# Modulation sums as row products on VectorE, neighbourhood bias added in the maximum pass

## What was changed

The pairs are gone from PE. The weights of groups 1 to 8 are laid out on the host with one output value a partition: tile t is 128 output values x 1024 inputs, 512 KB, and there are 128 tiles. `c` and `c_ctx`, each spread over 128 partitions (`c_rows`, 1 MB), are loaded once and passed through Silu by ACT. DVE then makes 128 values with one instruction: the product of the tile with the row, summed along the row into one column of `mods` (`tensor_tensor_reduce`, the product itself goes to `std_all` and is not used). Tiles whose values only the latent tokens need take one such sum, the others two: 224 sums in all.

The regions are three now: groups 1 to 3 in `ffn0` (48 tiles, 96 sums), 4 and 5 in `ffn1` (32 tiles, 64 sums), 6 to 8 in `ffn2` (48 tiles, 64 sums). A region's tiles are spread evenly over steps 4 to 66 of its 68 units (`step_of_tile`), and each tile is loaded into slot 2 or 3 in turn, behind the tile two before it. PE's and ACT's loops in the FFNs are loops again; DVE and SP are unrolled in three FFNs instead of two.

In the window softmax PE's bias matmul is gone. DVE adds the bias while it takes the maximum: one `tensor_tensor_reduce` writes bias minus scores back to the score bank and the minimum of it to `neg_max`; the exponential has scale -1. The bias is padded to 512 columns (4 MB).

```diff
+REGIONS = (("up0", "down0"), ("up1", "down1"), ("up2", "down2"))
+REGION_GROUPS = ((1, 2, 3), (4, 5), (6, 7, 8))
+MOD_TILES = 16 * (N_ADA - 1)
+MOD_FIRST, MOD_LAST = 4, 66
...
+def step_of_tile(t):
+    tiles = next(region_tiles(r) for r in range(len(REGIONS)) if t in region_tiles(r))
+    return MOD_FIRST + (t - tiles[0]) * (MOD_LAST - MOD_FIRST) // (len(tiles) - 1)
...
 def load_order():
...
+            due = [(t, 6 if t < tiles[2] else step_of_tile(t - 2) + 6) for t in tiles]
         for j in range(n):
-            q = at + j
-            if r is not None and q >= 6 and (q - 6) % STRIDE == 0:
-                order.append(("pair", 8 + r * REGION_PAIRS + (q - 6) // STRIDE))
+            order += [("mod", t) for t, q in due if q == at + j]
             order.append((name, j))
...
-        if name == "pair":
-            slots = (2, 3)
+        if name == "mod":
+            slots = (2 + j % 2,)
...
+    def by_column(w):
+        a = w.transpose(0, 2, 1).reshape(-1, P, D)
+        return np.ascontiguousarray(a[16:])
...
+    bias = np.concatenate([bias, np.zeros_like(bias)], 3)
...
-                        items.append(([(0, 512, q[half, t2, q0:q0 + P], k[half, t2, :]), (0, SEQ, ident, bias)],
-                                      512, None, [v[:, kt, 64 * h:64 * h + 64] for kt in range(4)]))
+                        items.append(([(0, 512, q[half, t2, q0:q0 + P], k[half, t2, :])], 512, bias, [v[:, kt, 64 * h:64 * h + 64] for kt in range(4)]))
...
+        def load_tile(sp, t):
+            unit_waits(sp, "mod", t)
+            slot = PLAN["mod", t][0]
+            sp.dma_start(raw[slot], dram["w_mod"][t]).then_inc(raw_loaded[slot], 16)
...
+            sp.dma_start(cond_rows[:, :, :].rearrange("p s k -> p (s k)"), dram["c_rows"]).then_inc(S("cond_rows_in"), 16)
...
-                    pool.dma_start(W(A_BIAS, 4096), dram["bias"].rearrange("p a b c -> p (a b c)")).then_inc(S("bias_in"), 16)
+                    pool.dma_start(W(A_BIAS, 8192), dram["bias"].rearrange("p a b c -> p (a b c)")).then_inc(S("bias_in"), 16)
...
+                if stage == "up0":
+                    act.wait_ge(S("cond_rows_in"), 16)
+                    for v in range(2):
+                        ins = act.activation(cond_rows[:, v], cond_rows[:, v], ACT.Silu)
+                    ins.then_inc(S("cond_rows_ready"), 1)
...
-            def copy_modulations(n):
-                act.wait_ge(pairs_done, 8 * n)
...
-                    if isinstance(i, int) and group_after(stage, i * bs + j - 2) is not None:
-                        take_modulations(group_after(stage, i * bs + j - 2))
+                    if stage in POSITION:
+                        for t in tiles_after(stage, i * bs + j):
+                            sum_columns(t)
...
+                    elif kind == "window":
+                        if t == 0:
+                            dve.wait_ge(S("bias_in"), 16)
+                        src = score_bank(kind, t)[:, 0:cols]
+                        dve.tensor_tensor_reduce(src, src, mask, -1.0, -NEG, ALU.add, ALU.min, neg_max(n0 + t))\
+                            .then_inc(S("max_ready"), 1)
...
+            def sum_columns(t):
+                slot, loads, _ = PLAN["mod", t]
+                dve.wait_ge(raw_loaded[slot], loads * 16)
+                if t:
+                    dve.wait_ge(tiles_done, t)
+                else:
+                    dve.wait_ge(S("cond_rows_ready"), 1)
+                for v in range(tile_vectors(t)):
+                    if v:
+                        link(ins)
+                    ins = dve.tensor_tensor_reduce(std_all[:, :], raw[slot], cond_rows[:, v], 1.0, 0.0, ALU.mult, ALU.add,
+                                                   mods[:, 16 + t, v:v + 1])
+                ins.then_inc(tiles_done, 1)
+                if t % 16 == 15:
+                    take_modulations(t // 16 + 1)
...
             def take_modulations(n):
-                dve.wait_ge(S("ada_turned"), n)
-                src = pair[0][:, 1].rearrange("p (c g r) -> p g c r", c=4, g=4)[:, :, :, 0:2]
+                dve.wait_ge(tiles_done, 16 * n)
                 dst = mods[:, 16 * n:16 * n + 16, :]
-                dve.tensor_copy(dst.rearrange("p (g c) s -> p g c s", g=4), src).then_inc(S("mods_copied"), 1)
...
-            def sum_modulations(p):
...
-                for g in range(4):
-                    at = 2 * UNIT + 512 * g
-                    ins = pe.matmul(pair[0][32 * g:32 * g + 2, 0], cond[:, k, 0:2], raw_all[:, at:at + 512], start=k == 0, stop=k == 7)
-                ins.then_inc(pairs_done, 1)
```

More of the change, by code:

```diff
@@ L67, with region_tiles, tiles_after, tile_vectors @@
 N_ADA = 2 * 9 * D // 2048
[L68 to L71, removed]
+REGIONS = (("up0", "down0"), ("up1", "down1"), ("up2", "down2"))
+REGION_GROUPS = ((1, 2, 3), (4, 5), (6, 7, 8))
 POSITION = {name: (r, COUNT[region[0]] if name == region[1] else 0) for r, region in enumerate(REGIONS) for name in region}
-def pair_after(stage, j):
-    if stage not in POSITION:
-        return None
-    r, at = POSITION[stage]
[L80 to L87, removed]
+MOD_TILES = 16 * (N_ADA - 1)
+MOD_FIRST, MOD_LAST = 4, 66
+def region_tiles(r):
+    groups = REGION_GROUPS[r]
+    return range(16 * (groups[0] - 1), 16 * groups[-1])
+def step_of_tile(t):
+    tiles = next(region_tiles(r) for r in range(len(REGIONS)) if t in region_tiles(r))
+    return MOD_FIRST + (t - tiles[0]) * (MOD_LAST - MOD_FIRST) // (len(tiles) - 1)
+def tiles_after(stage, j):
+    r, at = POSITION[stage]
+    return [t for t in region_tiles(r) if step_of_tile(t) == at + j]
+def tile_vectors(t):
+    layer, at = divmod(t + 16, N_MOD * KT)
+    return 1 if layer == 1 and at >= 5 * KT else 2
 def load_order():
@@ L94, in load_order @@
         r, at = POSITION.get(name, (None, 0))
+        due = []
+        if r is not None:
+            tiles = region_tiles(r)
+            due = [(t, 6 if t < tiles[2] else step_of_tile(t - 2) + 6) for t in tiles]
         for j in range(n):
-            q = at + j
-            if r is not None and q >= 6 and (q - 6) % STRIDE == 0:
-                order.append(("pair", 8 + r * REGION_PAIRS + (q - 6) // STRIDE))
+            order += [("mod", t) for t, q in due if q == at + j]
             order.append((name, j))
-        if r is not None and at:
-            order += [("pair", 8 + r * REGION_PAIRS + m) for m in range((at + n - 7) // STRIDE + 1, REGION_PAIRS)]
+        if at:
+            order += [("mod", t) for t, q in due if q >= at + n]
     return order
@@ L115, in load_plan @@
             holder[q] = (name, j)
-        if name != "pair":
-            loads[slots[0]] += 1
+        loads[slots[0]] += 1
         plan[name, j] = (slots[0], loads[slots[0]], waits)
@@ L297, in chunk_maker @@
     out["ada"] = by_group(f["ada_w"])
+    out["mod"] = by_column(f["ada_w"])
     return out
@@ L325, in host_inputs @@
     out.update(host_constants())
+    out.update(c_rows=np.concatenate([rows(f["c"][0]), rows(f["c_ctx"])], 1))
     out.update(params=np.concatenate([params[n] for n, _ in PARAMS], 1), x_t=x, bias=bias,
@@ L1059, in load_region @@
             for name, j in load_order():
-                if name == "pair" and 0 <= j - 8 - r * REGION_PAIRS < REGION_PAIRS:
-                    load_pair(sp, j)
+                if name == "mod" and j in region_tiles(r):
+                    load_tile(sp, j)
                 elif name in REGIONS[r] and (name, j) not in [("up0", u) for u in range(4)]:
@@ L1085, in _ @@
                     load_unit(sp, "up0", 0, j)
+            sp.dma_start(cond_rows[:, :, :].rearrange("p s k -> p (s k)"), dram["c_rows"]).then_inc(S("cond_rows_in"), 16)
             for ph in phases:
-                if ph in ("ffn0", "ffn1"):
+                if ph in ("ffn0", "ffn1", "ffn2"):
                     load_region(sp, int(ph[3]))
@@ L1206, in ffn_turn @@
                     act.activation(gbuf[j][:, 0:cols], lin[:, g, 0:cols], ACT.Silu).then_inc(lin_read[g], 1)
-                    for unit in (4 * i + g - 1, 4 * i + g):
-                        if stage in POSITION and group_after(stage, unit) is not None:
-                            copy_modulations(group_after(stage, unit))
             def ffn(stage, cols):
-                if stage in POSITION:
-                    for i in range(COUNT[stage] // 4):
-                        ffn_turn(stage, cols, i)
-                    return
+                if stage == "up0":
[3 more added lines that the diff above has]
+                    ins.then_inc(S("cond_rows_ready"), 1)
                 if stage in WIDE_FROM:
@@ L2205, in panels @@
                     first_group(stage, cols, norm_of, beside)
-                    for j in range(FIRST_GROUP):
-                        modulations_after(stage, j)
                     if between:
@@ L2212, in panels @@
                     first = 1
-                unrolled = GATES_FIRST // 2 if stage == "exp_up" else n if stage in POSITION or behind or n - first == 1 else first
```

(13 more changed lines are left out.)

71 lines of the change are left out of this document (22 added, 49 removed).

## The computation

```python
mod_l = (silu(c) @ ada_w[layer] + ada_b[layer])      # 9 vectors of 1024 a layer; mod_c the same from c_ctx
h = rmsnorm(x, g) * (1 + scale) + shift              # shift, scale, gate come from mod
x = x + 0.5 * gate * ((silu(h @ w_gate) * (h @ w_up)) @ w_down)        # half_ffn, twice a layer
s_win = q @ k_window * scale + bias                  # neighbourhood attention, layer 0
p = softmax(concat([s_win, s_ctx]))
```

## Baseline

| | us |
|---|---|
| median of three runs | 2578.88 |
| lowest and highest of them | 2577.39, 2583.35 |
| the profiled execution, its own time | 2582.78 |
| its span in the trace | 2581.0 |
| mean granted TensorE clock, share of full speed | 0.988 |
| PE busy | 2511.1 |
| DVE busy | 1537.3 |
| ACT busy | 589.0 |

### One profiled run, no edit

One profiled execution on the slowest core, in us unless ns is written; L12 is line 12 of the kernel. 1 busy time (PEld: TensorE's weight loads), 2 busy tenths in 40 slices (PEclk: granted clock), 3 DMA queues, 4 the chain that ended last, 5 costly groups with the idle time before them and its releaser, 6 DMA issues.

```text
span 2581.0 us, 36903 instructions
## 1 busy us (share of the span) xinstructions
PE 2511.1 (97%) x14390; PEld 2087.2 (81%) x14390; DVE 1537.3 (60%) x2433; ACT 589.0 (23%) x1159; POOL 5.0 (0%) x12
## 2 busy tenths in 40 slices
PE   7999999999999999999999989999999999999998
PEld 5777777877777777788888858888988999998887
DVE  5444444424644444555544738788687766788886
ACT  3000001133200000211100343521156522325401
POOL 0000000000000000000000000000000000000000
PEclk9999999999999999999999999999999999999999
DMA  7544544300354454332222304554443312345553
GB/s 275 181 177 164 182 173 177 106 25 29 122 180 176 165 181 172 119 114 93 95 95 99 95 30 146 182 194 160 164 147 107 107 58 82 132 147 190 184 196 110
DMA packets 89133, 356.80 MB, mean 138 GB/s; under 512 B 9840, under 2 KB 11120, under 8 KB 79408
## 3 DMA queue, kind: packets, MB, share of 16 engines
q1 hardware_dynamic: 87120, 349.32, 38.9%
q0 software_dynamic: 848, 4.67, 0.5%
q10 hardware_dynamic: 1040, 1.05, 0.1%
HBM read 353.95 MB, written 1.05 MB: 138 GB/s over the span
## 4 chain that ended last, share of the span: by engine, by line
PE 93%; DVE 4%; ACT 1%; issue 1%; DMA 1%; SPq 0%; DVEq 0%; ACTq 0%
PE lin L2094 19%; PE lin L2095 19%; PE lin L2096 19%; PE lin L2106 9%; PE lin L2107 5%; PE pair L2235 2%; PE pair L2335 2%; PE lin L2362 1%; PE lin L2110 1%; PE lin L2180 1%; PE lin L2176 1%; PE lin L2177 1%; PE pair L2750 1%; PE pair L2737 1%; PE lin L2116 1%
## 5 line engine op out<-in xcount | busy, mean ns | idle before, releaser
L2094 PE MATMUL lin<-h_all,whi 128*128 128x512 f32 (+1 forms) x1904 | 672.9, 353 | 11.1 <-DVE wlo L1497 5.9
L2095 PE MATMUL lin<-h_all,whi 128*128 128x512 f32 (+1 forms) x1904 | 660.5, 347 | 0.0
L2096 PE MATMUL lin<-h_all,wlo 128*128 128x512 f32 (+1 forms) x1904 | 659.8, 347 | 0.0
L1497 DVE TENSOR_TENSOR wlo<-raw_all,whi 128x1024 fp32r<-128x1024 f32 (+1 forms) x525 | 630.9, 1202 | 43.0 <-ACT whi L1250 16.3
L1496 DVE CAST whi<-raw_all 128x1024 fp32r<-128x1024 f32 (+2 forms) x396 | 267.3, 675 | 358.4 <-PE lin L2096 314.9
L2094 PEld LDWEIGHTS lin<-h_all,whi 128*128 128x128 f32 x1904 | 362.8, 191 | 97.4 <-issue 46.4
L2096 PEld LDWEIGHTS lin<-h_all,wlo 128*128 128x128 f32 x1904 | 362.5, 190 | 44.2
L2095 PEld LDWEIGHTS lin<-h_all,whi 128*128 128x128 f32 x1904 | 363.0, 191 | 42.2
L2094 PE MATMUL lin<-a_all,whi 128*128 128x512 f32 (+1 forms) x716 | 264.4, 369 | 4.2 <-DVE a_all L916 2.0
L2095 PE MATMUL lin<-a_all,whi 128*128 128x512 f32 (+1 forms) x716 | 260.5, 364 | 0.0
L2096 PE MATMUL lin<-a_all,wlo 128*128 128x512 f32 (+1 forms) x716 | 260.1, 363 | 0.0
(11 more groups left out here) (376 smaller groups left out, 2985.0 us busy)
## 6 DMA issues: line engine op xcount, KB each, us to landing
raw_all<-w_up SPq DMA_DIRECT2D x176, 512.0 KB, 3.5
raw_all<-w_ada SPq DMA_DIRECT2D x64, 1024.0 KB, 4.8
raw_all<-w_down SPq DMA_DIRECT2D x64, 512.0 KB, 3.5
raw_all<-w_exp_up SPq DMA_DIRECT2D x64, 512.0 KB, 3.5
raw_all<-w_exp_down SPq DMA_DIRECT2D x32, 512.0 KB, 4.1
raw_all<-w_down SPq DMA_DIRECT2D x32, 384.0 KB, 3.2
raw_all<-w_b_qk SPq DMA_DIRECT2D x24, 512.0 KB, 3.8
raw_all<-w_b_conv SPq DMA_DIRECT2D x24, 512.0 KB, 3.5
```

The source lines that it names most:

```text
L1497: dve.tensor_tensor(wlo[s][:, 0:n], r[:, 0:n], whi[s][:, 0:n].bitcast(F32), ALU.subtract)\
L2094: pe.matmul(out_, a, hi[n], start=start and n == 0, stop=False)
L2095: pe.matmul(out_, a, lo[n], start=False, stop=False)
L2096: ins = pe.matmul(out_, b, hi[n], start=False, stop=stop and n == len(cols) - 1)
```

## Measured

Change in run time: -3.6%.

The changed kernel takes **2487.05 us** (median of four runs, 2486.22 to 2488.19) against 2580.08 for the kernel before beside it: ratio 0.9639, 95% interval 0.9622 to 0.9656. The forecast was 2487.7. The unaltered kernel again gave 2488.80 against 2579.82, ratio 0.9645 (0.9628 to 0.9663). The profiled execution took 2486.22 us with a span of 2484.4, so the two spans lie 2581.0 - 2484.4 = 96.6 us apart.

The account below looks back on a forecast made before the run. PE was taken as the bound, busy 2511.1 of 2581.0 us. -40.0 - 44.2 - 7.0 = -91.2 us gave 2491.6 against the profiled execution and 2487.7 against the median; range 2480 to 2512, own bounds 2481 to 2497.

Parts of the forecast that it names:

- window softmax: Eight window steps without PE's bias product: 7.0 us saved, with ends at 7.8 and at -1.
- PE without the pairs: `ffn0` and `ffn1` shrink to `ffn2`'s measured 344.82 us, giving back 40.0 and 44.2 us.
- The price of a row product: One DVE sum on 1024 columns: 1211 ns, 83 for reading, some 30 for the wait, together 1.33 us.
- the lower bound of 1.21: Cheapest case for one DVE sum, in us, with reading and wait hidden.
- DVE's busy time rises by about 290: Sign that the forecast is right: DVE's busy time over the kernel grows by about 290 us.
- Room on DVE: In `ffn0`, DVE has 5.37 us free per two `up` units for 4.04 wanted, 8.2 per three `down` units for 6.0.
- The mark of 1.77: Cost per sum, in us, at which DVE is full in `ffn0`'s `up` and PE begins to wait.
- the rival of half rate: Sums cost 2.55 us, DVE bounds `ffn0`, 101 us lost, 2589 us; whole gain gone at about 2.45 a sum; chance 0.10.
- The end of a region: Last tile ahead of the last squares: DVE needs 8.1 of 9.5 us; norm not late, or under 1 us a region.
- Queues and slots: SP's new waits for tile sums hold it no longer than before, and two slots suffice for `ffn2`'s units: no cost.
- the window gives nothing: Rival in the window softmax: ACT's chain of exponential and copy takes PE's place, 2495 us; chance counted with the forecast.
- a window step takes 3.1 to 3.6 us: Sign that the forecast is right: each window softmax step takes 3.1 to 3.6 us after the change.

Follow-up runs that it names:

- 1.68: Changed kernel with the first 256 columns summed once more ahead of every sum, 1.68 us per sum: 2485.51 us, ratio 0.9639.
- 1.94: Changed kernel with the first 512 columns summed once more ahead of every sum, 1.94 us per sum: 2507.04 us, ratio 0.9721.
- 2.47: Changed kernel with all 1024 columns summed once more ahead of every sum, 2.47 us per sum: 2580.13 us, ratio 0.9999.
- the run with the sums by another instruction: Changed kernel with every row product made by scalar_tensor_tensor with accumulated output in place of tensor_tensor_reduce: 2489.03 us, ratio 0.9645.
- the window part alone: Kernel before with only the bias moved from PE to DVE's maximum pass, modulation sums left on PE as pairs: 2572.22 us, ratio 0.9974.

## Review

### Why the prediction was right, step by step

| step | forecast, us | profile, us |
|---|---|---|
| `ffn0` without pairs | -40.0 | 344.76 - 384.81 = -40.05 |
| `ffn1` without pairs | -44.2 | 344.77 - 389.00 = -44.23 |
| `ffn2` with sums | 0 | 344.79 - 344.82 = -0.03 |
| window softmax | -7.0 | 25.74 - 32.12 = -6.38 |
| start, to the first cut | 0 | 52.95 - 52.04 = +0.91 |
| all other stretches | 0 | -6.8 |
| span | -91.2 | -96.6 |

- **The sum.** The forecast lies 0.7 us from the first median. That is closer than the two medians of the unaltered kernel lie to each other (2487.05 and 2488.80), so the last microsecond of it is luck; the stages of the table are not.
- **PE without the pairs.** This was right to a tenth of a us. Using `ffn2` as a measured picture of the two other FFNs worked because PE's matmuls were the same in all three and nothing else ended there.
- **The price of a row product.** The instruction itself was put at 1211 ns and took 1221. The whole was put at 1.33 us and is 1.205: I added the 83 ns of reading and the wait to every sum, but the reading overlaps, and the first sum of a tile waits for nothing. It is the lower bound of 1.21; the error cost nothing in the sum, since anything up to 1.68 at least is hidden. The sign "DVE's busy time rises by about 290" was too high for the same reason: 259.
- **Room on DVE.** The mark of 1.77 lies between 1.68 (free) and 1.94 (17 us in `ffn0`), and the price that eats the whole gain, put at about 2.45, was met: at 2.47 the time is that of the kernel before. So the rival of half rate had the right total and failed on its condition alone; but that the total fits so well is in part luck. In the run with twice the sums, the three FFNs lose 68.1, 4.5 and 19.9 us. By the rival's working at 2.47, `ffn0` would lose 43 in `up`, 24 in `down` and 10 at the norm, 77, which is 9 too many, `ffn1` nothing and `ffn2` at most 17: single stages were off, their sum was not. PE's waits in `ffn0` with every sum twice are, for splits and at the norm:

```profile
PE lin L2121 <- DVE wlo L1501: 35.7, 22, 3.8
PE pair L2155 <- DVE hwork L1599: 13.6, 1, 13.6
```

With 0.5 us for another wait that is 49.8 of the 68.1 us. The other 18.4 are busy time of PE, 363.02 us in place of 344.66 for the same matmuls, at a mean clock of 0.96: a term that the rival's working does not have.

- **The end of a region.** "It just fits" was right: at `ffn0`'s end the norm begins without a wait. That it is the place where most is lost when DVE has too much was not said: at 1.94 the norm's wait of 9.84 us was the larger part of the 16.85 us lost there.
- **Queues and slots.** There is no sign of a late load on PE: its waits for splits are 7.1 us in four places, before as after. DVE waits for a transfer once in the FFNs, 0.9 us for a unit of `w_up` in `ffn2`, and PE does not wait there.
- **The window softmax.** The forecast was 0.6 too high. It took some 0.88 us off each of the eight steps; the first three gain 0.57, 0.57 and 0.70, the other five 0.91. The next scores of the first two steps wait for ACT, so there the rival "the window gives nothing" holds in part; why the third gains less is not shown. The sign "a window step takes 3.1 to 3.6 us" missed those two, which take 2.78 and 2.79. DVE's instruction was put at 678 + 83 ns, by a row that writes to SBUF; it took 715 + 141.
- **The rest.** 6.8 us of the difference between the two spans is not the change's. It stands mostly in three stretches, and in each of them another trace with the same instructions on PE takes almost as much longer, at a lower granted clock. 2.0 stand in the stretch that the repeat shows to vary by 1.7. 1.6 stand between the first context scores and the norm behind them, 70.15 us at clock 0.98 before and 68.54 at 1.00 after; the run with the sums by another instruction has 70.06 at 0.98. 3.0 stand behind `ffn2`, all of it in the first 140 us; here they are before, after, and in the repeat of the changed kernel:

```profile
1435.79:1575.47 139.68, 130.00 (x823) 105.16 (x823) 81.20 (x152) 55.81 (x118) 0.06 (x1) 0.98 0.23 74
```

```profile
1342.15:1478.88 136.73, 127.03 (x823) 103.63 (x823) 81.18 (x152) 55.80 (x118) 0.06 (x1) 1.00 0.24 76
```

```profile
1343.54:1482.77 139.23, 130.05 (x823) 105.52 (x824) 81.19 (x152) 55.79 (x118) 0.05 (x1) 0.98 0.25 75
```

The instructions are the same in number, and the changed kernel itself takes 139.23 us at the lower clock. All that follows takes 1005.5 us before and after, and 1005.6 in the repeat. Against the medians little of this remainder is left: 93.0 us in the first comparison, 91.0 in the second, 90.7 by the three FFNs and the window softmax. The start lies between 51.9 and 54.9 us in the runs, 53.86 in the window part alone, which starts as the kernel before does, so the 1 MB of rows does not show.

### What to carry to other kernels

If one stage of a kernel already runs without the work that a change removes, cut that stage out of the trace at two instructions that all copies of it share: it gives the saving to a tenth of a us, without a count of instructions. For work that moves to a second engine, the question is not how much it costs there but where that engine is full: work out the free time per period, name the price at which it is used up, and see how far the dearest plausible price lies from it; here a sum could cost 1.68 us for nothing, and at 2.47 the change would have been worthless. Work the room out where the moved work stands closest, too: an engine with free time over the whole stage can be full in a part of it. Look at the end of the stage apart from its periods: an engine that falls behind unseen is found out at the first norm that needs its last result.

### What the runs showed of the hardware

A product of two float32 operands in SBUF with an accumulated row sum runs as fast as a plain subtraction (1221 and 1225 ns on 1024 columns), by either of two instructions, and the next instruction starts some 1.15 us after it. Written back to PSUM, the accumulating instruction on 512 columns is a little slower than into SBUF, 715 against 678 ns, after:

```profile
L1769 DVE CUSTOM_DVE_ANT_0 work<-pair,work 128x512 f32<-128x512 f32 x16 | 10.8, 678 | 0.0
L1764 DVE CUSTOM_DVE_ANT_0 pair<-pair,work 128x512 f32<-128x512 f32 x16 | 10.8, 715 | 12.5 <-PE pair L2322 12.5
```

A wait of PE cost more than itself. Behind the 9.84 us without work the granted clock was 0.50 for 6 us; in the changed kernel, where the same norm begins without such a wait, it was 0.78 in the 6 us from the norm's start:

```profile
395.85:401.85 6.00, 5.91 (x33) 4.94 (x32) 2.18 (x6) 0.20 (x1) 1.20 (x2) 0.78 0.93 349
```

With every sum twice, `ffn0` lost 18.4 us to longer busy time of PE at a mean clock of 0.96, beside 49.8 us of waits.
